# Reordering the first transfers of a two-layer transformer: tokens onto the weights' queue, their norm ahead of two modulation chunks

## What was changed

The columns of the constants are reordered, so that identity, ones and "pick" stand first, and constants and parameters are each loaded in two parts: the first part early, the rest ahead of piece 11 of the stream, with a semaphore of its own that TensorE and VectorE wait for ahead of the rotary embedding. The tokens are loaded in two halves on SyncE's queue, between pieces 1 and 2. The tiles "ss" and "rs" move from behind chunk 3 to behind chunk 1 on all engines. VectorE scales all tokens right behind chunk 0, and forms the low parts in a loop of its own.

```diff
--- before.py
+++ after.py
@@ -55,8 +55,8 @@
 
 
 CONST, CONST_W = columns(
-    ("ident", 128), ("ones", 128), ("tri_f", 128), ("tri_b", 128), ("before", 128), ("rot", 128),
-    ("cos", 256), ("sin", 256), ("masks", 12 * 128), ("diag2", 128), ("iota", 256), ("lower8", 64), ("pick", 2))
+    ("ident", 128), ("ones", 128), ("pick", 2), ("tri_f", 128), ("tri_b", 128), ("before", 128), ("rot", 128),
+    ("cos", 256), ("sin", 256), ("masks", 12 * 128), ("diag2", 128), ("iota", 256), ("lower8", 64))
 PARAM, PARAM_W = columns(
     ("c", 256), ("g_pre_mix", 16), ("g_post_mix", 16), ("g_pre_ffn", 16), ("g_post_ffn", 16),
     ("b_mod", 96), ("g_q", 2), ("g_kv", 1), ("g_gla", 1), ("g_diff", 1),
@@ -100,8 +100,9 @@
             tiles.append(("mod", g))
             tiles.extend(("modT", x) for x in mod_rows(g))
 
-    mod(0, 1, 2, 3)
+    mod(0, 1)
     tiles.extend([("ss", 0), ("rs", 0)])
+    mod(2, 3)
     mod(4)
     split_linear("cq", "w_in_a", 0, COLS_A["cq"], COLS_A["ckv"], ("cq", 1))
     split_linear("ckv", "w_in_a", 0, COLS_A["ckv"], COLS_A["gq"], "kr")
@@ -531,13 +532,20 @@
 
         @block.sync
         def _(sp):
-            sp.dma_start(PR[:], param_dram).then_inc(sem("param_loaded"), 16)
+            early, first = PARAM["router"][0], CONST["tri_f"][0]
+            sp.dma_start(PR[:, 0:early], param_dram[:, 0:early]).then_inc(sem("param_loaded"), 16)
             for n, (_, _, k0, k1, c0, c1, _) in enumerate(pieces):
                 if n >= SLOTS:
 
                     wait_used(sp, pieces[n - SLOTS][6])
                 if n == 2:
-                    sp.dma_start(C[:], const_dram).then_inc(sem("const_loaded"), 16)
+                    sp.dma_start(C[:, 0:first], const_dram[:, 0:first]).then_inc(sem("const_loaded"), 16)
+                    for j in range(2):
+                        sp.dma_start(X[:, 4 * j:4 * j + 4, :], x_dram[512 * j:512 * j + 512, :].rearrange(
+                            "(k p) t -> p k t", p=128)).then_inc(sem("x_loaded"), 16)
+                if n == SLOTS + 4:
+                    sp.dma_start(C[:, first:CONST_W], const_dram[:, first:CONST_W]).then_inc(sem("rest_loaded"), 16)
+                    sp.dma_start(PR[:, early:PARAM_W], param_dram[:, early:PARAM_W]).then_inc(sem("rest_loaded"), 16)
                 w = (k1 - k0) * (c1 - c0)
                 sp.dma_start(slot(n)[:, 0:w], stream[n, :, 0:w]).then_inc(loaded[n % SLOTS], 16)
 
@@ -697,9 +705,9 @@
                 done(ins, ("rs", i))
 
             pe.wait_ge(sem("silu_c"), 1)
-            mod(0, 1, 2, 3)
+            mod(0, 1)
             norm_sum(0, lambda k: SQ0[:, k, :], T)
-            mod(4)
+            mod(2, 3, 4)
 
 
             def h_ready(stage):
@@ -733,6 +741,7 @@
                 b = claim(("v", t))
                 w = weight("ukv", 0).rearrange("p (h c) -> p h c", c=256)[:, :, 128:256]
                 done(mm(b, CKV[:, 128 * t:128 * t + 128], w, True, True), ("v", t))
+            pe.wait_ge(sem("rest_loaded"), 32)
             for p in range(2):
                 wait_drained(pe, ("qr", p))
                 b = claim(("rotq", p))
@@ -1210,9 +1219,6 @@
             act.wait_ge(sem("param_loaded"), 16)
             nc.scalar.activation(SC_[:], param("c"), ACT.Silu).then_inc(sem("silu_c"), 1)
 
-            wait_piece(act, 0)
-            act.dma_start(X, x_dram.rearrange("(k p) t -> p k t", p=128)).then_inc(sem("x_loaded"), 16)
-
             def mod(*chunks):
                 for g in chunks:
                     wait_written(act, ("mod", g))
@@ -1272,13 +1278,14 @@
                 wait_written(act, name)
                 drained_by(nc.scalar.activation(dst, bank(name) if src is None else src, func, **kw), name)
 
-            mod(0, 1)
-            act.wait_ge(sem("x_loaded"), 16)
+            mod(0)
+            act.wait_ge(sem("x_loaded"), 32)
             squares(X, SQ0, 0, T)
+            mod(1)
+            act.wait_ge(sem("eps_ready"), 3)
+            root_of(("ss", 0), D, T // 4)
             mod(2, 3)
-            act.wait_ge(sem("eps_ready"), 3)
             split(0)
-            root_of(("ss", 0), D, T // 4)
             modulate(0, 0, 0, (0, 1))
             split(1)
             split(2)
@@ -1681,10 +1688,14 @@
             for j, (a, b) in enumerate((("lq1", "lk1"), ("lq2", "lk2"))):
                 do(V_.tensor_tensor(TMP[:, 0:64], param(a), param(b), ALU.mult))
                 do(V_.reduce_sum(SMALL[:, 8 + j:9 + j], TMP[:, 0:64], axis=AX.X), ("dve_step", "lam_logits")[j])
-            mod(0, 1, 2, 3)
+            mod(0)
+            dve.wait_ge(sem("x_loaded"), 32)
+            scaled(0, X, 0, T)
+            mod(1, 2, 3)
             coefs(0, 0)
             split(0)
-            scaled(0, X, 0, T, 0)
+            for kt in range(KT):
+                input_low(0, kt)
             for k in range(1, 6):
                 split(k)
 
@@ -1705,6 +1716,7 @@
             for t in range(TT):
                 wait_written(dve, ("v", t))
                 drain(V_.tensor_copy(V[:, t, :], bank(("v", t))), ("v", t))
+            dve.wait_ge(sem("rest_loaded"), 32)
             for name, x in ((("rotq", 0), QR[:, 0, T_CTX:T]), (("rotq", 1), QR[:, 1, T_CTX:T]), ("rotk", KR[:, T_CTX:T])):
                 wait_written(dve, name)
                 drain(V_.tensor_tensor(TMP[:, 0:256], bank(name)[:, 0:256], const("sin"), ALU.mult), name)
```

## What the kernel has to compute

```python
silu_c = jax.nn.silu(c)[:, None, :]
silu_cx = jax.nn.silu(c_ctx)
...
    mod = jnp.split(silu_c @ w_mod[i] + b_mod[i], 6, axis=-1)
    modx = jnp.split(silu_cx @ w_mod[i] + b_mod[i], 6, axis=-1)

    h = _rmsnorm(x, g_pre_mix[i]) * (1.0 + mod[1]) + mod[0]
    hx = _rmsnorm(ctx, g_pre_mix[i]) * (1.0 + modx[1]) + modx[0]
    if i % 2 == 0:
        y, yx = _mixer_mla_gla(h, hx, w_in_a[j], ...
```

## Where the time went without the edit

| what | value |
|---|---|
| time, median of 3 runs (lowest to highest) | 2438.09 us (2438.02 to 2443.33) |
| the profiled execution's own time | 2445.07 us |
| its span | 2443.2 us |
| TensorE busy, share of the span | 92% |
| VectorE, ScalarE busy | 56%, 45% |
| share of TensorE's matmul in the chain that ended last | 82% |
| read from HBM | 472.47 MB, 194 GB/s over the span |

### One profiled run, no edit

How to read it: one execution, slowest core, us unless ns; L and a number is a source line. 1 busy time by engine, 2 the same in 40 slices (tenths; PEclk the granted TensorE clock), 3 DMA queues, 4 the chain that set the end, 5 groups by cost and what they waited for, 6 DMA issues and landing times.

```text
span 2443.2 us, 26243 instructions
## 1 busy us (share of the span) xinstructions
PE 2255.6 (92%) x11072; PEld 1774.0 (73%) x11072; DVE 1376.7 (56%) x1303; ACT 1088.4 (45%) x1039; POOL 0.2 (0%) x4
## 2 busy tenths in 40 slices
PE   5999899799999979867899998999999999899996
PEld 2864675478878859646787877888878787788885
DVE  1415761332232152662787965556879698465696
ACT  2423311332222252242675754445757576444573
POOL 0000000000000000000000000000000000000000
PEclk9997878899999989878899999999999999999998
DMA  8130431422222242202397965666969698466593
GB/s 349 58 117 39 156 121 69 172 87 104 93 97 86 87 155 104 104 1 104 160 370 286 388 244 203 225 224 244 380 266 388 259 395 312 166 217 224 215 384 139
DMA packets 67040, 475.75 MB, mean 195 GB/s; under 512 B 7232, under 2 KB 8384, under 8 KB 9920
## 3 DMA queue, kind: packets, MB, share of 16 engines
q1 hardware_dynamic: 65840, 471.45, 50.6%
q10 hardware_dynamic: 1040, 2.10, 0.2%
HBM read 472.47 MB, written 1.05 MB: 194 GB/s over the span
## 4 chain that ended last, share of the span: by engine, by line
PE 82%; DVE 10%; ACT 4%; issue 2%; DMA 1%; DVEq 0%; ACTq 0%; SPq 0%
PE PS L576 78%; PE PS L865 2%; PE PS L1037 1%; DVE W_LO L1958 1%; DVE AREA L1820 1%; DMA X<-x_dram 1%; ACT W_HI L1208 1%; DVE X L1667 1%; ACT H L1251 1%; ACT AREA L1237 1%; DVE AREA L1658 1%; DVE STAT L1738 1%; DVE H L1624 0%; DVE W_LO L1644 0%; DVE AREA L1747 0%
## 5 line engine op out<-in xcount | busy, mean ns | idle before, releaser
L1958 DVE TENSOR_TENSOR W_LO<-RAW,W_HI 128x2048 fp32r<-128x2048 f32 x336 | 765.2, 2291 | 207.8 <-ACT W_HI L1208 205.8
L1208 ACT ACTIVATE W_HI<-RAW 128x2048 fp32r<-128x2048 f32 x336 | 638.8, 1914 | 235.5 <-PE PS L576 235.5
L576 PE MATMUL PS<-W_HI,XH 128*128 128x512 f32 x1120 | 449.5, 401 | 29.7 <-issue 17.3
L576 PE MATMUL PS<-W_LO,XH 128*128 128x512 f32 x1120 | 441.5, 394 | 0.0
L576 PE MATMUL PS<-W_HI,XL 128*128 128x512 f32 x896 | 355.0, 396 | 0.0
L576 PE MATMUL PS<-AREA_R 128*128 128x512 f32 (+2 forms) x960 | 350.2, 365 | 4.6 <-DVE W_LO L1644 1.8
L576 PE MATMUL PS<-H_R,AREA_R 128*128 128x512 f32 (+2 forms) x760 | 289.3, 381 | 0.0
L576 PEld LDWEIGHTS PS<-W_HI,XH 128*128 128x128 f32 x1120 | 214.0, 191 | 78.1 <-issue 23.8
L1644 DVE TENSOR_TENSOR W_LO<-RAW,AREA_R 128x2048 fp32r<-128x2048 f32 (+2 forms) x54 | 121.1, 2248 | 256.4 <-ACT AREA_R L1268 256.3
L576 PE MATMUL PS<-AREA 64*128 64x128 f32 (+6 forms) x1264 | 220.7, 376 | 32.5 <-issue 12.8
L576 PEld LDWEIGHTS PS<-W_LO,XH 128*128 128x128 f32 x1120 | 214.4, 191 | 43.2
(11 more groups left out here) (199 smaller groups left out, 2068.7 us busy)
## 6 DMA issues: line engine op xcount, KB each, us to landing
RAW<-stream_dram SPq DMA_DIRECT2D x444, 1024.0 KB, 5.4
X<-x_dram ACTq DMA_DIRECT2D x1, 2048.0 KB, 29.1
CONST<-const_dram SPq DMA_DIRECT2D x1, 1633.0 KB, 12.8
RAW<-stream_dram SPq DMA_DIRECT2D x2, 768.0 KB, 9.2
out_dram<-X SPq DMA_DIRECT2D x1, 1024.0 KB, 4.5
PARAM<-param_dram SPq DMA_DIRECT2D x1, 882.5 KB, 4.6
RAW<-stream_dram SPq DMA_DIRECT2D x1, 512.0 KB, 3.6
RAW<-stream_dram SPq DMA_DIRECT2D x1, 128.0 KB, 2.3
```

What stands on the lines that cost most here:

```text
L576: return nc.tensor.matmul(out, lhsT, rhs, start=start, stop=stop)
L1208: nc.scalar.activation(high_part(g, 0, PIECE), slot(n_pre + g), ACT.Copy).then_inc(sem("hi_made"), 1)
L1958: V_.tensor_tensor(low_part(g, 0, PIECE), slot(n_pre + g), high_part(g, 0, PIECE).bitcast(f32), ALU.subtract).then_inc(sem("lo_made"), 1)
```

## A guess before measuring

With the tokens early, TensorE's order, not bandwidth, was to end the entry's last wait. Modulation would begin 9.7 us earlier, then ScalarE pace, then TensorE limit; 9 to 10 us reach the end: 2428.5 us, between 2424.0 and 2434.0 us.

## Measured

Change in run time: -0.36%.

The changed kernel took 2430.69 us in the median of 7 runs (2423.82 to 2434.56), the kernel before 2439.13 us in 7 runs (2435.77 to 2443.33). The ratio is 0.9964, with a 95% interval of 0.9948 to 0.9979, so 8.8 us fewer by the ratio (5.1 to 12.7 us). The profiled execution took 2434.56 us; its span is 2432.7 us, against 2443.2 us.

A forecast was written before the change was run, and what follows sets the result against it.

The forecast's parts named there:

- the side that had been given 0.72: Whole kernel: faster by over 0.3%, chance 0.72; slower had 0.04.
- a change within 0.3%: Whole kernel: time within 0.3% of the kernel before, chance 0.24.
- Arrivals: Entry transfers: tokens land near 14 or 15 us, chunk 1 near 20, chunk 3 near 30, first projection's first piece near 37.
- The forecast's way to a slower kernel: Entry: X needs its 29 us regardless, holds the weights; first projection near 65 us instead of 58, some 2444 us; slower 0.04.
- the sum of TensorE's work behind the norm: Entry: from 31 us, two chunks at 3.6 us and three transpose groups at 1.9 us; coefficients ready near 45 us.
- ScalarE would pace the first projection: Behind modulation's start: 1.08 us modulation and some 0.55 us copying per tile, 13 us for eight; second projection near 61 us.
- 9 to 10 us of the entry reach the end: From the second projection on, TensorE is the limit in both kernels, so 9 to 10 us reach the end.

## Looking back

### Why the prediction was nearly right in time, and wrong in three of its terms

**The main cause is the arrival of the tokens.** ScalarE's squares can start on them at 15.06 us instead of 37.15 us. With the new transfers alone, and every engine in its old order, the modulation of the tokens begins at 47.38 us instead of 54.58 us, the 7.2 us are still there at 188 us, and the time is 0.997 of the kernel before (7.3 us). The new order alone, with the old transfers, brings nothing: the modulation begins 2.4 us later than before, and the time is 0.9993 of before, with an interval that holds 1. On top of early tokens the order adds 5.0 us (42.43 us against 47.38 us; 6.4 us by a second trace of the changed kernel, which has 40.99 us); with the old order and only the root put ahead of the first split, the modulation began at 45.02 us, so some 2.4 us of it are the root's place, by one trace of each. The new transfers are two changes in one: the tokens on the weights' queue, and 2 MB of constants and parameters put off. With constants and parameters loaded whole again in the changed kernel the modulation began at 46.12 us, which is 3.7 us of the 12.2 us lost (5.1 us by the second trace) and still 8.5 us ahead of the kernel before. The tokens' part stands alone between two of the kernels: the new order with the old transfers, and the changed kernel with constants and parameters whole, differ only in the queue and the halves by which the tokens come. Between these the modulation begins at 46.12 instead of 56.99 us, 10.9 us earlier, and the medians on the same chip are 2437.09 and 2443.54 us.

**The time.** 2428.5 us was forecast, between 2424.0 and 2434.0 us; 2430.69 us was measured, 8.4 us below before where 9.6 us had been expected. A second measurement, beside other runs of the kernel before, gave 11.3 us. The ratios are 0.36% and 0.5% below 1, on the side that had been given 0.72; the first interval, 0.21% to 0.52%, does not exclude a change within 0.3%.

**Arrivals: right within 2 us.** Tokens were forecast at 14 or 15 us, chunk 1 near 20 us, both from the bytes ahead of them at 0.41 to 0.43 MB per us; they ended the waits at 15.06 and 20.05 us. Chunk 3 was forecast near 30 us and the first piece of the first projection near 37 us: in the kernel with the new transfers and the old order, where they were waited for, the waits ended at 29.85 and 38.66 us. The forecast's way to a slower kernel, that X needs its 29 us whatever shares the engines, is refuted: on the weights' queue the halves of X landed 9.8 and 11.8 us after their issue, the weights ahead of them included. With constants and parameters loaded whole ahead of the tokens, which is 2 MB more, chunk 1 came 5.0 us later, as the bytes say.

**The first term that failed is the sum of TensorE's work behind the norm.** It took chunks at 3.6 us and transposes at 1.9 us, as the kernel before has them, and the modulation near 45 us. It began at 42.43 us: chunk 2 took 3.64 us, but chunk 3 took 1.92 us and the transposes behind it 1.05 us, because TensorE, at work without a gap from 30.25 us on, was at 2.4 GHz from about 36 us, by these durations. In the kernel before it ran with gaps until 51 us, and every chunk of the entry was done at the lower level. Against that the sum had left out the load of ScalarE's table ahead of the root, 1.28 us with nothing beside it (in the kernel before it ran beside the sums): chunk 2 started at 32.25 us where 31 us had been forecast.

**The second is that ScalarE would pace the first projection.** TensorE did, after a start at the lower clock. In windows of the changed kernel (stretch, its length, then busy time and instructions of TensorE, its weight loads, VectorE, ScalarE and GpSimd, then granted clock, DMA share and GB/s) the granted clock fell to 0.57 just as the projection began:

```profile
42.00:46.00 4.00, 1.66 (x17) 0.39 (x10) 3.33 (x4) 3.96 (x9) 0.00 (x0) 1.00 1.02 405
46.00:50.00 4.00, 4.00 (x11) 3.17 (x12) 1.81 (x3) 4.00 (x10) 0.00 (x0) 0.57 1.01 426
50.00:58.00 8.00, 8.00 (x36) 6.61 (x36) 4.90 (x7) 8.00 (x13) 0.00 (x0) 1.00 0.89 373
```

A matmul then followed the one before after 0.43 us (47.23 to 47.66 us) instead of 0.23 us (50.30 to 50.53 us), for some 3.4 us, and the chain of waits has TensorE alone from the first matmul of this projection on. What made the clock fall isn't shown. TensorE had just been idle for 2.34 us, waiting for the first low part; but in the kernel before it waited 1.32 us for the same low part and then ran at 0.23 us per matmul, and in the second trace of the changed kernel the fall came ahead of the gap, in chunk 4:

```profile
35.56 1.92 PE L584 MATMUL PS<-RAW,SC 128*32 128x512 f32 x16
...
40.20 3.08 PE L584 MATMUL PS<-RAW,SC 128*32 128x512 f32 x16
...
44.47 0.76 PE L584 MATMUL PS<-AREA_R 128*128 128x512 f32 x1 [1.19 <-DVE H_R L1644]
```

Without the fall the step holds: in the changed kernel with constants and parameters whole, TensorE ran this projection at the higher clock, and its groups of six matmuls began 1.50 us apart (52.52, 54.02, 55.53 us), as did ScalarE's tiles (51.63, 53.14, 54.65 us).

The fall cost little. From the start of the modulation to the second tile of the second projection 16.7 us passed in the changed kernel, 16.2 us in the one with constants and parameters whole, and 17.2 us in the kernel before. That tile began at 59.16 us in the changed kernel and at 71.75 us before, 12.6 us earlier, where 10 us had been forecast; the difference is almost all the earlier start of the modulation, 12.2 us where 9.7 us had been forecast.

**The third is that 9 to 10 us of the entry reach the end.** At VectorE's first step of the linear attention, 187.59 us in the kernel before, the changed kernel is 12.6 us ahead in its first trace (174.99 us) and 14.1 us in its second (173.47 us), both against the one trace of the kernel before. At the end it is 10.5 us ahead in the first and 20.0 us in the second, so single traces don't tell the end; the medians differ by 8.4 and 11.3 us. In the first trace 2.2 us of the lead are lost between 187 and 273 us, 1.4 us of them in one stretch: 254.0 to 273.0 us, 19.1 us long at a granted clock of 0.80 in the kernel before, took 20.5 us at 0.72 in the changed one. In the second trace of the changed kernel the answering stretch took 19.2 us at 0.81, so that loss belongs to the one execution. The rest of the uncertainty isn't in the entry either: from the first split of the experts' weights to the last residual all seven traces, of the kernel before, the changed kernel and its variants, do the same instructions, and take 1265.1 to 1272.5 us: 1272.3 us in the kernel before, 1272.5 and 1265.3 us in the two traces of the changed one. Whether any of the entry's gain is always given back stays open; the two intervals, 5 to 13 us and 8 to 16 us, hold both the whole of it and two thirds of it. So it is in part luck that 9.6 us came near the 8.4 and 11.3 us measured: the entry gained 2.6 us and more above its forecast, and what of that reaches the end is known only to some 4 us either way.

### What to carry to other kernels

Count the bytes that stand ahead of each first use: a transfer that shares the engines with a long stream on another queue may land when the stream allows it, not when its size would. When an input comes earlier, look at every engine's order for work that now stands behind a wait that it doesn't need; here the root behind a weight split cost some 2.4 us. And take TensorE's time for moved work from rows at the clock that it will have there: the same 16 matmuls took 3.64 or 1.92 us here, and the first 3 to 4 us of a dense stage ran at the lower level in five of the seven traces.

### What the runs showed of the hardware

**A second queue gets a small share.** In the kernel before X needed 29.14 us for 2.10 MB from its issue, 72 GB/s, while all queues together moved 411 GB/s (8 to 37 us): 18%. In that stretch X's queue moved 1040 of the profile's packets, 2.0 KB each, and the weights' queue 1265, 7.8 KB each: nearly as many packets, and bytes by their size. The Trainium skill, "DMA: Bandwidth & Descriptors", section "Queues, rings and completion order", says that each DMA engine takes turns between the queues that have work for it, by packets of several descriptors. If the packets of both queues hold equally many descriptors, which no run here shows, turns would give X 2.0 of 9.8 KB, 21%, an estimate; the 18% measured agree roughly.

**TensorE's clock in a stage that starts and stops.** A chunk's 16 matmuls took 3.64 us at 53.09 us in the kernel before and 1.92 us at 37.00 us in the changed one. The Trainium skill, "TensorE: Matmul & The Clock Gate", section "What's actually happening", says that the lower clock is the default and that activity releases it; these two agree, since the faster chunk has the longer unbroken work ahead of it, 6.75 us against 2.01 us. Unbroken work isn't all that counts: in the second trace of the changed kernel chunk 4 took 3.08 us at 40.20 us, though TensorE had been at work from 30.01 us on with one gap of 0.75 us, and chunk 3 had taken 1.92 us.

**The granted clock isn't shown from the start in every trace.** Windows of the first and of the second trace of the changed kernel, same work:

```profile
20.00:28.00 8.00, 7.30 (x80) 4.89 (x80) 0.17 (x1) 1.13 (x2) 0.00 (x0) 1.00 1.02 424
```

```profile
20.00:28.00 8.00, 7.12 (x80) 4.70 (x74) 0.17 (x1) 1.37 (x2) 0.00 (x0) 0.55 1.01 420
```

The first says 1.00, the second 0.55, but in both the eight transposes took 1.87 us and the sums 3.64 us in this stretch, the times of 1.2 GHz. Early in a trace the durations tell the level; the granted clock may not.
